# A hybrid attention layer on eight cores: gates in a row, a filled last pair, the norm weight in the K/V weights, bf16 weight copies in DRAM

### What is the reference?

```python
def encoder_layer(h, norm_w, w_in, q_norm_a, k_norm_a, q_norm_b, k_norm_b, rpb, w_out, rope_tabs):
    u = rms_norm(h, norm_w) @ w_in            # [2048] -> [6656]
    qa, ka, va, za, qb, kb, vb, zb = jnp.split(u, split_points(), axis=-1)
    qa = apply_axial_rope(rms_norm(qa, q_norm_a), rope_tabs)      # 8 heads of 128
    ka = apply_axial_rope(rms_norm(ka, k_norm_a), rope_tabs)      # 2 K/V heads
    ya = global_gqa(qa, ka, va) * jax.nn.silu(za)                 # over all tokens
    qb, kb = rms_norm(qb, q_norm_b), rms_norm(kb, k_norm_b)       # 8 heads of 128
    yb = neighbourhood_attention(qb, kb, vb, rpb) * jax.nn.silu(zb)   # 8 x 16 window + meta, bias rpb
    return h + jnp.concatenate([ya, yb], axis=-1) @ w_out         # [2048] -> [2048]
```

### What was edited?

The plan draws the projections otherwise: `2n+8` steps inside a round, two after it, and the rest (gates above all) behind the transposes. The last pair's round draws 17 steps of `kvphase`, in buffers of its own (`SB3`, `PTB3`). VAE tiles stand in a rotated order (`vpos`). In the prompt sequence the K/V weights are multiplied by the norm weight once and the K/V tiles are plain copies. The rope factors of the queries are loaded once and multiplied by the gain. During the first full attention 32 weight groups are copied to bf16 in DRAM, and loaded from there. The host lays the weights out by group. The bias table `rpbf` is loaded later.

```diff
+    def cast(g):
+        P.add("cast", {"g": g}, dcast=16)
+        cast_at[g] = P.get("dcast")
...
-        for _ in pipe(items, [(0, bs), (0, badd), (0, bexp), (1, bpv), (1, bfin)]):
-            for _ in range(3):
+        done = 0
+        for n, _ in enumerate(pipe(items, [(0, bs), (0, badd), (0, bexp), (1, bpv), (1, bfin)])):
+            want = min(inside, (n + 1) * inside // 16)
+            for _ in range(want - done):
                 next(gen, None)
+            done = want
+        for _ in range(after):
+            next(gen, None)
...
-        for _ in pipe(units, [(0, score), (2, apv)]):
-            pass
+        todo = [g for g in groups[26:34] + groups[34:50] + groups[50:58] if g not in cast_at] if seq["tag"] == "p" else []
+        for n, _ in enumerate(pipe(units, [(0, score), (2, apv)])):
+            if todo and n % 15 == 1:
+                cast(todo.pop(0))
...
-        for hp in range(4):
-            gen = iter(())
-            if hp < 3:
-                bias(seq, hp + 1)
-                gen = bproj(seq, hp + 1)
-            battn(seq, hp, gen)
+        n = seq["slots"] + 1
+        for hp in range(3):
+            bias(seq, hp + 1)
+            gen = bproj(seq, hp + 1)
+            battn(seq, hp, gen, 2 * n + 8, 2)
             for _ in gen:
                 pass
-        for _ in kvphase(seq):
+            if p and hp == 1:
+                P.add("wsc", {}, wsc=1)
+        P.add("qrld", {"tag": seq["tag"], "row_free": P.get("proj")}, dqr=16)
+        r_free[0] = dict(P.cnt)
+        gen = kvphase(seq)
+        battn(seq, 3, gen, 17, 0)
+        for _ in gen:
             pass
...
-                    POOL.dma_start(out=ws[s["slot"]][:], in_=w_src(s["g"])).then_inc(sem[f"dw{s['slot']}"], 16)
+                    src = w_grp
+                    if s["cast"]:
+                        po.wait_ge("dcast", s["cast"])
+                        src = wbf
+                    POOL.dma_start(out=ws[s["slot"]][:].rearrange("p c n -> p (c n)"), in_=src[s["g"], :, :]).then_inc(sem[f"dw{s['slot']}"], 16)
+                elif kind == "cast":
+                    po.wait_ge("asc", at("asc"))
+                    POOL.dma_start(out=wbf[s["g"], :, :], in_=w_grp[s["g"], :, :]).then_inc(sem["dcast"], 16)
...
+                elif kind == "kst" and s["g"] == 0:
...
+                    for h2 in range(2):
+                        POOL.tensor_tensor(out=ov[:, :, :, h2, :], in0=xv[:, :, :, 1 - h2, :],
+                                           in1=sv[:, :, h2, :].unsqueeze(1).broadcast_to([128, 2, 2, 32]), op=ALU.mult)
+                    POOL.tensor_tensor(out=heads(wt1[b][:]), in0=heads(wk[k][:]), in1=rq[:, s["j"], 0, :].unsqueeze(1).broadcast_to([128, 2, 128]),
+                                       op=ALU.mult).then_inc(sem["qp"], 1)
...
+                elif kind == "wsc":
+                    dv.wait_ge("dwk", at("dwk"))
+                    for c in range(16):
+                        ins = DVE.tensor_scalar(out=wkv[:, c, :], in0=wkv[:, c, :], scalar1=normw[:, c:c + 1], scalar2=None, op0=ALU.mult)
+                    ins.then_inc(sem["wsc"], 1)
...
+                    elif s.get("plain"):
+                        dv.wait_ge("proj", s["pfree"])
+                        DVE.tensor_copy(out=xnT[:, s["slot"], :, :].rearrange("p c t -> p (c t)"), in_=pair_bf(s["pair"])).then_inc(pr, 1)
...
                     if s["g"] == 0:
-                        r0 = at("qr")
-                        dv.wait_ge(f"drope{s['r']}", s["rope_at"])
-                        Cb = rope_t[s["r"]][:, 0, :].unsqueeze(1).broadcast_to([128, 2, 128])
-                        DVE.tensor_tensor(out=heads(wt1[b][:]), in0=heads(wxg[b][:]), in1=Cb, op=ALU.mult).then_inc(sem["qr"], 1)
-                        dv.wait_ge("qr", r0 + 1)
                         DVE.tensor_tensor(out=wt1[b][:], in0=wt1[b][:], in1=wt2[b][:], op=ALU.add).then_inc(sem["qr"], 1)
-                        dv.wait_ge("qr", r0 + 2)
+                        dv.wait_ge("qr", at("qr") + 1)
```

More of the change, by code:

```diff
@@ L13 @@
 D = 2048
-DIN = 6656
 HD = 128
@@ L57, in pipe, with vpos @@
         yield
+def vpos(seq, c):
+    return (c + 51) % 64 if c < seq["nk"] else 64
 def make_plan():
@@ L71, in issue @@
             i = len(loaded) % 2
-            P.add("wl", {"g": groups[len(loaded)], "slot": i}, **{f"dw{i}": 16})
+            g = groups[len(loaded)]
+            P.add("wl", {"g": g, "slot": i, "cast": cast_at.get(g)}, **{f"dw{i}": 16})
             loaded.append((i, P.get(f"dw{i}")))
@@ L137, in kst @@
         if it["what"] == "qk":
-            P.add("kst", it, qst=4, qp=(4 if it["g"] == 1 else 2) if it.get("rope") else 0)
+            P.add("kst", it, qst=4, qp={0: 1, 1: 4}.get(it["g"], 0))
             it["qst"], it["qp"] = P.get("qst"), P.get("qp")
@@ L157, in kv @@
         it["k"] = P.num("k")
+        it["r_free"] = dict(r_free[0] if it["t"] < 13 else P.cnt)
+        for name in ("sc", "pv", "xtr", "asc"):
+            it["r_free"][name] = it["r_free"].get(name, 0)
         P.add("kv", {**it, "xT": xT[it["slot"]]}, proj=1)
@@ L229, in kvphase @@
         nk = seq["nk"]
-        P.add("ones_a", {"pv_at": P.get("pv")})
         items = []
         for t in range(nk + 1):
-            it = {"t": t, "np": 128 if t < nk else 16, "what": "qk", "g": 1, "dst": "KAT", "tag": seq["tag"], "rope": (seq["tag"], t)}
-            if t == nk:
+            it = {"t": t, "np": 128 if t < nk else 16, "what": "qk", "g": 1, "dst": "KAT", "tag": seq["tag"], "rope": (seq["tag"], t), "vt": vpos(seq, t)}
+            if t == nk and seq["tag"] == "p":
+                it.update(src=("p", META), slot=10 + t % 2, plain=True)
+            elif t == nk:
                 it["slot"] = META
             elif seq["tag"] == "p":
-                it.update(src=("xall", t), slot=10 + t % 2)
+                it.update(src=("xall", t), slot=10 + t % 2, plain=True)
             elif t < 10:
@@ L309, in make_plan @@
     for seq in SEQS:
[L310 to L313, removed]
+        p = seq["tag"] == "p"
+        gen = bproj(seq, 0)
+        if p:
+            for i, _ in enumerate(norms(seq)):
+                if i == 6:
+                    P.add("rpb", {}, dcr=16)
                 if i >= 4:
                     next(gen)
-        else:
-            gen = bproj(seq, 0)
         bias(seq, 0)
@@ L400, in build_program @@
         xnT = place("xnT", [128, 13, 16, 128], BF16)
+        o_xt = cursor[0] - 13 * 4096
+        QR = {"p": place("QRp", [128, 8, 2, 128], F32, o_xt), "s": place("QRs", [128, 8, 2, 128], F32, o_xt + 10 * 4096)}
         OTB = place("OTB", [128, 8, 1024], BF16)
@@ L419, in build_program @@
         OTA = place("OTA", [128, 8, 1024], BF16, o_r + 43520)
-        rpbt = place("rpbt", [128, 3720], F32, o_r)
-        gsqt = place("gsqt", [128, 512], F32, o_r + 14880)
+        rpbt = place("rpbt", [128, 3720], F32, o_r + 43520)
         o_g = area(13312)
+        gsqt = place("gsqt", [128, 512], F32, o_g)
         rope_t = [place(f"rope{i}", [128, 2, 128], F32, o_g + 1024 * i) for i in range(4)]
@@ L428, in build_program @@
         SB = [place(f"SB{i}", [128, 768], F32, o_g + 3072 * i) for i in range(2)]
+        SB3 = [place(f"SB3_{i}", [128, 768], F32, o_r + 3584 + 3072 * i) for i in range(2)]
+        PTB3 = [place(f"PTB3_{i}", [128, 768], BF16, o_r + 9728 + 1536 * i) for i in range(3)]
         OE = [place(f"OE{i}", [128, 2, 2, 129], F32, o_g + 2112 * i) for i in range(2)]
@@ L491, in sync_program @@
             SP.dma_start(out=normw[:], in_=normw_t[:, :]).then_inc(sem["dc"], 16)
-            for gi in range(4):
-                SP.dma_start(out=gt[:, gi, :], in_=gains[gi:gi + 1, :].partition_broadcast(128)).then_inc(sem["dc"], 16)
-            SP.dma_start(out=rpbt[:], in_=rpbf[0:1, :].partition_broadcast(128)).then_inc(sem["dc"], 16)
+            SP.dma_start(out=gt[:].rearrange("p g d -> p (g d)"), in_=gains[0:1, :].partition_broadcast(128)).then_inc(sem["dc"], 16)
             for s in P.steps:
@@ L504, in sync_program @@
                     SP.dma_start(out=xf[i][:], in_=rows(s)).then_inc(sem[f"dxf{i}"], 16)
+                elif kind == "rpb":
+                    SP.dma_start(out=rpbt[:], in_=rpbf[0:1, :].partition_broadcast(128)).then_inc(sem["dcr"], 16)
+                elif kind == "qrld":
+                    sp.wait_ge("proj", s["row_free"])
+                    SP.dma_start(out=QR[s["tag"]][:], in_=ropes[s["tag"] + "q"][0:8, :, :, :].rearrange("j p a d -> p j a d")).then_inc(sem["dqr"], 16)
                 elif kind == "rope":
@@ L540, in pool_program @@
                     po.wait_ge("proj", s["out"])
+                    po.wait_ge("sh", 4 if hp == 1 else 0)
                     dst = BIAS[hp % 2][:].rearrange("p c h n -> p (c h n)")[:, 0:s["ncls"] * 1536]
                     POOL.dma_start(out=dst, in_=biases[s["tag"]][hp, :, :, :].rearrange("p c n -> p (c n)")).then_inc(sem[f"dbias{hp % 2}"], 16)
-                elif kind == "kst" and s.get("rope"):
```

(61 more changed lines are left out.)

73 lines of the change are left out of this document (33 added, 40 removed).

### What does the profiler show before the change?

One profiled execution on the slowest core, in us unless ns is written; L12 is line 12 of the kernel. 1 busy time (PEld: TensorE's weight loads), 2 busy tenths in 40 slices (PEclk: granted clock), 3 DMA queues, 4 the chain that ended last, 5 costly groups with the idle time before them and its releaser, 6 DMA issues.

```text
span 2695.1 us, 59173 instructions; the slowest of 8 cores (2667.6 to 2695.1 us)
## 1 busy us (share of the span) xinstructions
PE 2309.5 (86%) x20948; PEld 1678.6 (62%) x20948; DVE 1113.6 (41%) x2225; ACT 1511.3 (56%) x3271; POOL 549.0 (20%) x973
## 2 busy tenths in 40 slices
PE   3897979589999789999999957799797778799988
PEld 2786867444444576555555535688686645585577
DVE  5643545489998630000000013334454357702222
ACT  3444454477776337999999911124444445339900
POOL 0000000068888740000000000000000038710000
PEclk9998989699999999999999978999898889999999
DMA  8673343166664551000000078865443214560079
GB/s 197 132 109 58 52 62 48 35 226 231 233 234 172 91 83 17 1 1 2 1 2 1 2 150 194 175 105 71 58 56 50 32 52 108 93 81 2 2 155 190
DMA packets 209953, 240.13 MB, mean 89 GB/s; under 512 B 9472, under 2 KB 196608, under 8 KB 196608
## 3 DMA queue, kind: packets, MB, share of 16 engines
q0 software_dynamic: 137520, 83.92, 23.8%
q1 hardware_dynamic: 53712, 135.63, 15.5%
q10 hardware_dynamic: 18432, 16.79, 1.8%
HBM read 303.44 MB, written 16.78 MB: 119 GB/s over the span
## 4 chain that ended last, share of the span: by engine, by line
PE 58%; DMA 13%; DVE 9%; issue 7%; ACT 7%; POOL 5%; DVEq 0%; ACTq 0%; SPq 0%; POOLq 0%
PE psA L822 15%; PE psB L822 14%; PE psB L872 13%; PE psA L859 10%; DMA xf<-xall 3%; DMA ws<-w_out 3%; POOL wt L558 3%; PE psA L798 2%; DVE xb L667 2%; DMA y<-ysb 2%; ACT xb L582 2%; ACT PTB L618 2%; DMA xres<-xloc_p 1%; POOL wxg L549 1%; PE psA L848 1%
## 5 line engine op out<-in xcount | busy, mean ns | idle before, releaser
L626 ACT ACTIVATE PT<-psA,negc 128x1024 bf16<-128x1024 f32 x640 | 649.9, 1186 | 7.5 <-PE psA L859 5.1
L872 PEld LDWEIGHTS psB<-VAE,PT 128*128 128x128 bf16 (+1 forms) x5248 | 316.8, 97 | 274.4 <-issue 251.6
L822 PE MATMUL psB<-ws,xnT 128*128 128x256 bf16 x3584 | 445.7, 279 | 24.8 <-ACT ZGB L612 20.2
L822 PE MATMUL psA<-ws,xnT 128*128 128x256 bf16 x3584 | 446.2, 280 | 20.1 <-ACT ZGB L612 19.7
L872 PE MATMUL psB<-VAE,PT 128*128 128x129 bf16 (+1 forms) x5248 | 407.6, 219 | 19.8 <-DVE OE L766 12.6
L822 PEld LDWEIGHTS psB<-ws,xnT 128*128 128x128 bf16 x3584 | 350.3, 100 | 77.6 <-issue 30.3
L822 PEld LDWEIGHTS psA<-ws,xnT 128*128 128x128 bf16 x3584 | 351.3, 100 | 72.7 <-issue 24.6
L859 PE MATMUL psA<-QTA,KAT 128*128 128x512 bf16 (+1 forms) x1312 | 394.5, 381 | 0.6 <-ACT OGA L612 0.6
L599 ACT ACTIVATE junk<-wk 128x128 bf16<-128x128 f32 x612 | 184.1, 301 | 259.9 <-DVE wk L695 251.9
L766 DVE COPY OE<-psB 128x516 f32<-128x516 f32 x32 | 22.3, 696 | 706.9 <-PE psB L872 706.9
L582 ACT ACTIVATE xb<-xf 128x2048 bf16<-128x2048 f32 x93 | 177.6, 1910 | 212.1 <-PE psA L798 64.8
(11 more groups left out here) (86 smaller groups left out, 2535.4 us busy)
## 6 DMA issues: line engine op xcount, KB each, us to landing
xf<-xall SPq DMA_DIRECT2D x64, 1024.0 KB, 5.6
ws<-w_in POOLq DMA_DIRECT2D x48, 1024.0 KB, 9.7
ws<-w_out POOLq DMA_DIRECT2D x16, 1024.0 KB, 15.4
y<-ysb ACTq DMA_DIRECT2D x128, 128.0 KB, 5.9
xf<-xloc_p SPq DMA_DIRECT2D x13, 1024.0 KB, 5.1
xf<-xloc_s SPq DMA_DIRECT2D x10, 1024.0 KB, 10.5
rope<-rope_p SPq DMA_DIRECT2D x65, 128.0 KB, 5.5
xres<-xloc_p SPq DMA_DIRECT2D x64, 128.0 KB, 7.0
```

The lines of the kernel that those rows point to most:

```text
L626: ACTE.activation(out=PT[p][:].rearrange("p (a n) -> p a n", a=2), in_=psA[:, 2 * pr:2 * pr + 2, :], func=ACT.Exp, bias=negc[:, 0:1]).then ...
L822: ins = PE.matmul(proj_bank(pu)[:, 0:n], lhsT=lhs, rhs=w[:, c, :], start=(c == 0), stop=(c == 15))
L872: ins = PE.matmul(pso(j), lhsT=pt[:m, i * 512 + j * 128:i * 512 + (j + 1) * 128], rhs=VAE[:m, c, g, 0:129], start=(s["u"] == 0 and i == 0 ...
```

### How fast was the old version?

| | |
|---|---|
| time, three runs | 2688.83, 2691.0, 2703.65 us (median 2691.0) |
| profiled execution | 2696.19 us, span of the slowest core 2695.1 us |
| TensorE (PE) busy | 2309.5 us, 86% |
| ScalarE (ACT) busy | 1511.3 us, 56% |
| VectorE (DVE) busy | 1113.6 us, 41% |
| GpSimd (POOL) busy | 549.0 us, 20% |
| queue of casting loads (q0) | 137520 packets, 83.92 MB, 23.8% of 16 engines |
| hardware queue q1 | 53712 packets, 135.63 MB, 15.5% of 16 engines |

### What was expected?

It took TensorE as nearly full in projections and neighbourhood attention, DMA as the limit in the first output projection, ScalarE in full attention. Gains summing to 208 us, discounted to 185, gave 2506 us, range 2450 to 2570.

### Did it help?

Run time went down by 8.8%.

| | before | after |
|---|---|---|
| time, median | 2695.3 us (four runs) | 2459.3 us (2457.82, 2459.28, 2462.02) |
| ratio after to before | | 0.9124, 95% interval 0.9087 to 0.9162 |
| profiled execution | 2696.19 us | 2557.93 us |
| span of the core shown | 2695.1 us (core 1) | 2458.3 us (core 5) |
| TensorE busy | 2309.5 us | 2238.3 us |

The change made the kernel 8.8% faster. In three further executions of the changed kernel, the profiled one among them, the cores of one die ran at a lower clock (0.82 to 0.92) and ended some 100 to 220 us later, so all that follows is read from executions and cores without that, in the changed kernel's profile cores 4 to 7 (2447.0 to 2458.3 us).

The account below looks back on a forecast made before the run.

Parts of the forecast that it names:

- the rounds: Neighbourhood attention with the next projections: gates in a row take 9 us off each of six rounds, 54 us.
- the norm weight: K/V tiles: taking it out relieves VectorE, but two input buffers hold 5 us a tile; 5 us, used up by the metadata tile.
- the output projections: First one: six of eight weight groups at half the bytes give 45 us; second one and projections behind it, 12 more.
- the start: Head of the chain: the bias table's load of 15.72 us leaves it, 12 us gained.
- The filled last pair: Last pair's attention, some 45 us: filled with K/V tiles it gives back 25 us in the first sequence, 20 in the second.
- The query projections: Query projection of full attention: fewer GpSimd operations and no waits on rope loads give back 40 of 48 us.
- the ring of two input buffers: K/V tiles: it holds the pace at 5 us a tile although VectorE is relieved.
- The discount of 23 us for parts that fall into each other: Whole kernel: the summed gain of 208 us was discounted to 185, for pipelines that fall into each other.
- The strongest way to the other side: 32 DRAM copies take 25 us each, weight loads behind the attention wait some 270 us, end at 2770 us.

### Why was the prediction right or wrong?

The kernel became faster by 8.8%, 2695.3 to 2459.3 us. The main cause, with some 105 of the 236 us, is the order of the projections drawn into the neighbourhood attention: with three projection steps after each attention step again, and everything else changed, it took 2564.5 us, 105 us more. In that order ScalarE alternates between the gates' table and that of the exponentials, and TensorE stands behind both. With the old draw and the gates in the exponentials' function, so that only one table load remained of 51, it took 2491.3 us. So 73 us of the 105 are the switches and what hangs on them, and 32 us are the order itself. The rest of the gain: the query projections, the last pair's attention filled with K/V tiles, the weight copies with their layout, and the cheaper K/V tiles.

The forecast was 2506 us with a range of 2450 to 2570. The direction was right and the range held the time, but the likeliest value was 47 us too high. Four terms of the sum were mis-sized: two were too small (the rounds, the norm weight), two too large (the output projections, the start).

- **The rounds: forecast 54 us, measured 105.** The step took the matmuls of a round of 114 us to fill 101 of it and so saw room for 9 us in each of six. But TensorE was busy only 96.2 us of a round, some of that at the lower clock, so the room was twice that. It also counted the four table loads ahead of exponentials in 50 us; three more stood there ahead of gates. Windows of one round before (core 1) and one after (core 5):

```profile
267.00:382.00 115.00, 96.17 (x925) 82.40 (x924) 52.15 (x146) 52.33 (x158) 5.13 (x5) 0.93 0.39 55
```

```profile
240.00:336.00 96.00, 89.65 (x917) 78.19 (x915) 51.41 (x146) 44.40 (x152) 2.64 (x5) 1.00 0.36 65
```

  TensorE idle fell from 18.8 to 6.4 us, which is 12.5; and its busy time fell from 96.2 to 89.7 us with the same work, which is 6.5. That second part is the clock: the granted clock of the round went from 0.93 to 1.00. Before, TensorE stood still eight times in two rounds, some 3.2 us each, behind exponentials and gates (25.8 us, so 12.9 a round). Its waits from 267 to 497 us, core 1 (us in total, times, longest):

```profile
PE psA L848 <- ACT PTB L618: 13.0, 4, 3.4
PE psA L822 <- ACT ZGB L612: 6.5, 2, 3.3
PE psB L822 <- ACT ZGB L612: 6.3, 2, 3.1
```

  On this core the 50 us windows with these stalls show a clock of 0.83 to 0.86, that is, part of them at 1.2 GHz in place of 2.4, and those without, 1.00. One such window:

```profile
350.00:400.00 50.00, 34.83 (x317) 29.22 (x315) 17.38 (x45) 25.42 (x60) 1.71 (x2) 0.86 0.49 74
```

  A stall was therefore paid twice, once as idle time and once in the clock, and the 9 us of the forecast did not cover the first. The Trainium skill ("ScalarE: Activation LUTs", section "What ACT_TABLE_LOAD costs") puts a switch to another set at 1283 ns for the load and about 1380 ns for a drain, 2.66 us in all, more than the load alone. The traces agree on 1283 ns, and their stalls of 3.1 to 3.4 us are nearer to its whole than to the load.

- **The filled last pair: forecast 45 us, measured 40.** With its attention left unfilled the kernel took 2499.1 us. The sum of the term was nearly right, 23 us in the prompt and 16 in the sample where 25 and 20 were forecast.

- **The query projections: forecast 40 us, about 38 to 40 in the traces.** From the last K/V tile to the last query tile it went from 97.1 to 79.3 us and from 97.9 to 77.9; over the cores, means of 98.7 and 98.0 to 78.7 and 78.0. The size came true. No run undid this part alone, so how fewer GpSimd operations and the missing rope loads share it stays open.

- **The first output projection, limited by DMA: forecast 45 us, on the average core 30, and of these some 20 by the weights; for the last one and the projections behind it 12 more, measured some 4.** The stretch was sized on the slowest core (204.8 us), where the mean of the eight was 192.9; after it is 162.5. With the weights loaded in f32 from their old layout it took 182.8 us and the whole kernel 2491.2 us: copies and layout are worth 32 us in all, about 4 of them in the last output projection (133.6 to 129.2 us, means). The step took the whole load of 42.54 us as a wait of TensorE, which stood 28.0 us for it on that core and 23 to 28 on others; that wait is gone. The direction was right, the limit too: over the whole stage the DMA share fell from 0.87 to 0.78 and the clock rose from 0.87 to 0.96. Some 10 us of this stage's gain came with the rest of the change and no run tells from what.

- **Taking the norm weight out of the tiles: forecast nothing (5 us, used up by one tile more); measured 26.** The step that failed is that, with VectorE relieved or not, the ring of two input buffers alone holds the pace at 5 us a tile. The ring does stand in the chain of waits, but VectorE's scaling is one of its links, and VectorE was busy 46.7 and 48.0 of 50 us there already before (windows from 600 and 650 us, core 1). With the multiplication in every tile VectorE was busy 47 to 49 of 50 us, the scaling had 1483 ns in place of 1286, and the kernel took 2485.6 us. The filled stretch, where attention joins the tiles, needs the relief more: the forecast sized filling and relief apart. The Trainium skill ("VectorE: DVE Perf Modes", section "The perf-mode tier table (the rule you actually need)") lets a multiplication of two tensors with an operand in PSUM take one element at a time and a copy from there up to two. The rows agree, with 2288 ns for the multiplication and 1217 ns for the copy of the same 2048 elements.

- **The late bias table: forecast 12 us, about 3 in the traces.** Its 15.72 us did leave the chain, and the first normalised tile is ready 12 us earlier. But the stretch behind it gave most of that back. The 13 tiles of the prompt, core 5 before, then core 5 after:

```profile
L679 DVE TENSOR_TENSOR xnT<-psA,normw x13: 2290/2291/2292, 32.4 to 91.9; 128x2048 bf16<-128x2048 bf16 x13
```

```profile
L756 DVE TENSOR_TENSOR xnT<-psA,normw x13: 2290/2291/2293, 20.3 to 92.9; 128x2048 bf16<-128x2048 bf16 x13
```

  The first starts at 20.3 us in place of 32.4, the last at 92.9 in place of 91.9. Over the cores the first starts 13 us earlier (19.4 in place of 32.8 us, means) and the last 3 us (92.1 in place of 95.1), and the first round's scores come at 149 to 152 us in place of 150 to 156. The same table is now loaded among the tokens (issued at 44 to 47 us, landed 11 to 13 us later), and one token tile more is loaded; that these took the rest is argued, no run undid it.

- **The discount of 23 us for parts that fall into each other was about right.** What the runs give for the single parts is 105 (rounds), 40 (filling), 26 (norm weight) and 32 (weights), and the traces 40 (queries), 3 (start) and 10 (the rest of the first output projection): 256 us against 236 measured between the two times. So some 20 us are missing from the whole. Whether the parts overlap by that, or whether what the change adds (one tile more, copies in DRAM) costs it, no run tells.

- **The strongest way to the other side, copies of 25 us each and an end at 2770 us, did not come.** The copies landed after 8.0 us in the median, one every 15 units of the attention, and the full attention was as long with them (584.7 us) as without (584.5 us, means of the cores).

From the forecast sum of 208 us to the 256 us of the parts: 51 more from the rounds, 26 more from the norm weight, 15 less from the output projections (32 and 10 in place of 45 and 12), 9 less from the start, 5 less from the filling. That is 48; 3 more as 20 us were lost in place of 23; and 4 less as the forecast started from 2691.0 us and not from 2695.3: the 47 us. So the total came near because errors of both signs partly cancelled, and the likeliest value owes something to luck.

### What carries over to other kernels?

Where two functions of different tables alternate on an engine beside a full TensorE, price the stall and the lower clock behind it, not the table load: here 50 table loads of 1.283 us (64 us of ScalarE's time) stood behind 73 us of the kernel's, though only 8 of the 16 in two rounds stopped TensorE. Put a row of the one function behind the other where the data allows.

Size a stage on all cores, not on the slowest one, and check what a load that leaves the head of the chain meets where it is put. Before filling a hole of one engine with other work, sum the second-busiest engine's time in the mix: here VectorE had 48 of 50 us in the filled stretch until a cheaper copy relieved it.

### What was not expected of the hardware?

The same f32 weight groups, cast to bf16 on the way, loaded from runs of 16 KB in place of 1 KB, took less of the DMA engines (23.0% against 33.4% of them in the last output projection) and yet made the kernel 19 us slower (2510.4 against 2491.2 us). The last output projection took about 155 us in place of 134, and single stores of the result were waited for up to 6.0 us there in place of 2.6 on the cores compared. That large packets hold up small stores is argued, not shown.

A copy from DRAM to DRAM with a cast, of 2 MB in f32, landed in 8.0 us in the median, no slower than the load of the same group on chip (8.6 us), and 32 of them beside the full attention cost it nothing that the traces show (584.7 us with them, 584.5 without).
